# Layer 0 projections of a two-layer hybrid backbone: places for five rotary steps, a second bank for the conv values, another order of the row loads

**Profile.** How to read it: one execution, slowest core, us unless ns; L and a number is a source line. 1 busy time by engine, 2 the same in 40 slices (tenths; PEclk the granted TensorE clock), 3 DMA queues, 4 the chain that set the end, 5 groups by cost and what they waited for, 6 DMA issues and landing times.

```text
span 1259.3 us, 18979 instructions; the slowest of 8 cores (1244.5 to 1259.3 us)
## 1 busy us (share of the span) xinstructions
PE 1026.3 (81%) x6260; PEld 416.7 (33%) x6260; DVE 657.1 (52%) x877; ACT 699.7 (56%) x909; POOL 90.6 (7%) x139
## 2 busy tenths in 40 slices
PE   5767575866989999898888987599899999987873
PEld 1233232443323333232334444244343333322331
DVE  0437373554232332424367788652422868677676
ACT  2345353355979898897975564212224766765121
POOL 4110110000000000000000111200100000000011
PEclk9888787887999999999999998799899999988897
DMA  9981614247111111140311243612312123020455
GB/s 178 176 218 34 101 34 68 35 72 129 47 35 44 36 44 36 26 87 23 113 48 71 100 134 119 143 74 26 38 38 25 19 34 59 2 35 1 151 211 190
DMA packets 58331, 96.11 MB, mean 76 GB/s; under 512 B 17399, under 2 KB 39383, under 8 KB 57853
## 3 DMA queue, kind: packets, MB, share of 16 engines
q0 software_dynamic: 37648, 32.18, 18.1%
q1 hardware_dynamic: 20590, 62.72, 15.4%
HBM read 100.53 MB, written 16.81 MB: 93 GB/s over the span
## 4 chain that ended last, share of the span: by engine, by line
PE 49%; DVE 18%; issue 12%; DMA 10%; ACT 7%; POOL 1%; DVEq 1%; another core or an unknown queue 1%; SPq 0%; ACTq 0%; POOLq 0%
PE PS L742 6%; PE PS L1506 6%; DMA YT<-w_ada 5%; PE PS L753 5%; PE PS L758 4%; ACT ARENA L801 3%; PE PS L774 3%; PE PS L920 3%; PE PS L1485 3%; PE PS L1258 2%; PE PS L1266 2%; PE PS L1538 2%; PE PS L1518 2%; PE PS L469 2%; DVE ARENA L1181 2%
## 5 line engine op out<-in xcount | busy, mean ns | idle before, releaser
L801 ACT ACTIVATE ARENA<-PS 128x1024 bf16<-128x1024 f32 (+1 forms) x296 | 279.3, 1015 | 40.5 <-PE PS L742 39.1
L1596 ACT ACTIVATE ARENA<-PS 128x1024 bf16<-128x1024 f32 (+1 forms) x112 | 108.3, 996 | 55.9 <-PE PS L1518 55.8
L742 PE MATMUL PS<-ARENA 64*128 64x512 bf16 (+1 forms) x592 | 115.9, 389 | 16.0 <-ACT ARENA L801 9.2
L753 PE MATMUL PS<-ARENA 128*64 128x512 bf16 (+1 forms) x592 | 118.0, 395 | 9.3 <-DVE YT L815 9.3
L758 PE MATMUL PS<-ARENA 128*64 128x512 bf16 (+1 forms) x592 | 114.7, 383 | 5.9 <-DVE ARENA L811 5.5
L1506 PE MATMUL PS<-HT,W 128*128 128x512 bf16 (+1 forms) x416 | 95.8, 376 | 0.2 <-ACT ARENA L1574 0.2
L821 DVE TENSOR_SCALAR YT<-PS,VT 128x512 bf16<-128x512 f32 (+1 forms) x20 | 13.9, 697 | 143.4 <-PE PS L774 143.4
L920 PE MATMUL PS<-HT,W 128*128 128x512 bf16 (+1 forms) x320 | 69.1, 371 | 9.6 <-ACT ARENA L1003 5.5
L937 PE MATMUL PS<-ARENA,YT 128*128 128x512 bf16 x288 | 72.6, 407 | 3.5 <-DVE ARENA L1072 1.9
L1159 PE MATMUL PS<-W,YT 128*128 128x512 bf16 x256 | 60.1, 394 | 17.7 <-DVE ARENA L1181 11.3
L742 PEld LDWEIGHTS PS<-ARENA 64*128 64x128 bf16 x592 | 30.3, 93 | 126.4 <-issue 126.4
(11 more groups left out here) (203 smaller groups left out, 1619.4 us busy)
## 6 DMA issues: line engine op xcount, KB each, us to landing
YT<-w_ada POOLq DMA_DIRECT2D x12, 1024.0 KB, 10.6
XTB<-x SPq DMA_DIRECT2D x16, 512.0 KB, 6.2
xs<-ARENA SPq DMA_DIRECT2D x16, 512.0 KB, 3.0
out<-ARENA SPq DMA_DIRECT2D x16, 512.0 KB, 2.9
W<-w_in POOLq DMA_DIRECT2D x6, 1024.0 KB, 27.6
XTB<-xs SPq DMA_DIRECT2D x11, 512.0 KB, 4.0
ARENA<-ARENA SPq DMA_DIRECT2D x64, 82.7 KB, 2.1
ARENA<-x SPq DMA_DIRECT2D x10, 512.0 KB, 4.6
```

The source lines that it names most:

```text
L742: m = pe.matmul(PSt[n % 2][:, h * 512:h * 512 + qn], KT[64 * h:64 * (h + 1), kt * 128:(kt + 1) * 128], QT[64 * h:64 * (h + 1), p, q0:q0 + ...
L753: pe.matmul(bank(4 + u % 2)[64 * h:64 * (h + 1), 0:qn], VA0[:, kt, 128 * h:128 * h + 64], PTs[n % 4][:, h, 0:qn], start=first, stop=last)
L801: act.activation(PTs[n % 4][:, :, 0:qn], PSt[n % 2][:, :].rearrange("p (a n) -> p a n", a=2)[:, :, 0:qn], AF.Exp, scale=0.125).then_inc(at ...
L1596: act.activation(PT[n % 3][:, :, 0:used], PSt[n % 2][:, :].rearrange("p (h q) -> p h q", h=2)[:, :, 0:used], AF.Exp).then_inc(ne_a, 1)
```

**Old kernel.**

- time, median of 3 runs: 1309.48 us (1263.96 to 1350.36)
- profiled execution: its time / span of its slowest core: 1260.82 us / 1259.3 us
- spans of the 8 cores: 1244.5 to 1259.3 us
- granted TensorE clock, mean of a core: 0.920 to 0.933
- busy: PE, ACT, DVE, POOL: 1026.3, 699.7, 657.1, 90.6 us
- chain that ended last: PE 49%, DVE 18%, issue 12%, DMA 10%, ACT 7%

**Reference program.**

```python
shift, scale, gate = adaln(c[:, None, :], w_ada, b_ada)
h = rms_norm(x, norm_g) * (1 + scale) + shift          # the same for the context
u = h @ w_in                                           # 1024 -> 2816
a_val, a_gate = u[..., :512], u[..., 512:1024]
q, k, v, z = ...                                       # 512, 128, 128, 1024 wide
q = axial_rope(rms_norm(q, qn_g))                      # (a cos - b sin, a sin + b cos)
k = axial_rope(rms_norm(k, kn_g))
y_b = blocked_attn(q, k, v)                            # over context and latent keys
u = a_val * jax.nn.sigmoid(a_gate)                     # then a depthwise conv of 31 taps
...
```

**Modification.** The gain copies get five places (UQ), the swapped values and the 1/rms three each, in memory that is free at that time (the sigmoid buffers, the scratch of the squares, the two h tiles); waits guard the borrowed places. Conv values alternate between banks 1 and 4, and the rotary projections between banks 2 and 3 (before: 2, 3, 4). TensorE does each transpose about half a conv pair later, so the first conv pair, the first row and the second gate come ahead of the first transpose. In blocks 1 and 2, GpSimd issues the load of the block's second row after its first rstd instead of after its fourth.

```diff
     def act_square0(act, t):
+        if t >= 10 and t % 4 == 2:
+            act.wait_ge(px_out, 5 * ((t - 6) // 4 - 1) + 3)
     def dve_modulate0(dve, t):
+        if t >= 8 and t % 4 == 0:
+            dve.wait_ge(px_out, 5 * (t // 4 - 1))
     def pool_row_load(pool, r):
-        if r < 2:
+        if r == 0:
+    UQ = [SIGs[0], SIGs[1], NJUNK[:].bitcast(F32), T1s[0], T1s[1]]
+    XSQ = [XSs[0], XSs[1], HB0[0].bitcast(F32)]
+    RRQ = [RRs[0], RRs[1], HB0[1].bitcast(F32)]
+    VBANK = [1, 4]
     def pool_l0(pool):
             for t in range(4 * b + 6, min(4 * b + 10, NT)):
                 pool_rstd(pool, t, t)
-            if b >= 1:
+                if b >= 1 and t == 4 * b + 6:
+                    pool_row_load(pool, 2 * b - 1)
+            if b >= 3:
                 pool_row_load(pool, 2 * b - 1)
-                if b < 4:
-                    pool_row_load(pool, 2 * b)
+            if 1 <= b < 4:
+                pool_row_load(pool, 2 * b)
     def pe_l0(pe):
                 m.then_inc(cv_ag, 1)
+                if cc >= 1 and 4 * b + 3 + cc < NT:
+                    pe_transpose0(pe, 4 * b + 3 + cc)
-                if n > 0:
-                    pe.wait_ge(cv_glu, n)
+                if n > 1:
+                    pe.wait_ge(cv_glu, n - 1)
-                    m = pe.matmul(bank(1)[:, 0:bn], ...
+                    m = pe.matmul(bank(VBANK[n % 2])[:, 0:bn], ...
-                if 4 * b + 4 + cc < NT:
-                    pe_transpose0(pe, 4 * b + 4 + cc)
                 if b >= 1 and cc in (0, 3):
                     pe_row(pe, 2 * b - 2 + cc // 3)
+                if cc == 3 and 4 * b + 7 < NT:
+                    pe_transpose0(pe, 4 * b + 7)
-                if q >= 3:
-                    pe.wait_ge(px_u, q - 2)
+                if q >= 2:
+                    pe.wait_ge(px_u, q - 1)
-                    m = pe.matmul(bank(2 + q % 3)[:, 0:bn], ...
+                    m = pe.matmul(bank(2 + q % 2)[:, 0:bn], ...
     def act_l0(act):
-            if q >= 2:
-                act.wait_ge(px_out, q - 1)
+            if q % 5 < 2:
+                act.wait_ge(cv_glu, 4 * (q // 5) + 3 + q % 5)
+            elif q % 5 == 2:
+                act.wait_ge(nm_sq, min(4 * (q // 5) + 10, NT))
+            elif q >= 5:
+                act.wait_ge(px_out, q - 4)
-            act.activation(T1s[q % 2][:, 0:n], bank(2 + q % 3)[:, 0:n], AF.Copy, ...
+            act.activation(UQ[q % 5][:, 0:n], bank(2 + q % 2)[:, 0:n], AF.Copy, ...
         def rstd(q):
-            if q >= 2:
-                act.wait_ge(px_out, q - 1)
-            act.activation(RRs[q % 2][:, 0:n], ...
+            if q >= 3:
+                act.wait_ge(px_out, q - 2)
+            if q % 3 == 2:
+                act.wait_ge(nm_tr, min(4 * (q // 5) + 8, NT))
+            act.activation(RRQ[q % 3][:, 0:n], ...
+                if b > 0 and cc < 2:
+                    act.wait_ge(px_out, 5 * b - 4 + cc)
                 act.activation(SIGs[n % 2][:, 0:bn], bank(0)[:, 0:bn], AF.Sigmoid)...
-                if t < NT:
+                if cc >= 1 and t - 1 < NT:
+                    act_ht(act, t - 1, t - 1)
+                if cc == 3 and t < NT:
                     act_ht(act, t, t)
     def dve_l0(dve):
-            U, XS = T1s[q % 2][:, 0:bn], XSs[q % 2][:, 0:bn]
+            U, XS = UQ[q % 5][:, 0:bn], XSQ[q % 3][:, 0:bn]
             dve.wait_ge(px_u, q + 1)
+            if q % 3 == 2:
+                dve.wait_ge(nm_tr, min(4 * (q // 5) + 8, NT))
+            if q >= 3:
+                dve.wait_ge(px_out, q - 2)
             dve.stream_shuffle(XS, U, SWAP).then_inc(px_sh, 1)
```

More of the change, by code:

```diff
@@ L573, in pe_l0 @@
                 m.then_inc(cv_ag, 1)
+                if cc >= 1 and 4 * b + 3 + cc < NT:
+                    pe_transpose0(pe, 4 * b + 3 + cc)
                 if n == 0:
                     pe.wait_ge(d_w0, w0_at['conv'])
-                if n > 0:
-                    pe.wait_ge(cv_glu, n)
+                if n > 1:
+                    pe.wait_ge(cv_glu, n - 1)
                 for k in range(KC):
-                    m = pe.matmul(bank(1)[:, 0:bn], W0[:, k, cc * 128:(cc + 1) * 128], HT[:, k, b0:b0 + bn],
+                    m = pe.matmul(bank(VBANK[n % 2])[:, 0:bn], W0[:, k, cc * 128:(cc + 1) * 128], HT[:, k, b0:b0 + bn],
                                   start=(k == 0), stop=(k == KC - 1))
                 m.then_inc(cv_av, 1)
-                if 4 * b + 4 + cc < NT:
-                    pe_transpose0(pe, 4 * b + 4 + cc)
                 if b >= 1 and cc in (0, 3):
                     pe_row(pe, 2 * b - 2 + cc // 3)
+                if cc == 3 and 4 * b + 7 < NT:
+                    pe_transpose0(pe, 4 * b + 7)
             if b == 0:
@@ L591, in pe_l0 @@
                     pe.wait_ge(d_w1, w1_at['q0'])
-                if q >= 3:
-                    pe.wait_ge(px_u, q - 2)
+                if q >= 2:
+                    pe.wait_ge(px_u, q - 1)
                 for k in range(KC):
                     w = WKV[:, k, 0:128] if i == 0 else W1[:, k, (i - 1) * 128:i * 128]
-                    m = pe.matmul(bank(2 + q % 3)[:, 0:bn], w, HT[:, k, b0:b0 + bn], start=(k == 0), stop=(k == KC - 1))
+                    m = pe.matmul(bank(2 + q % 2)[:, 0:bn], w, HT[:, k, b0:b0 + bn], start=(k == 0), stop=(k == KC - 1))
                 m.then_inc(px_pe, 1)
@@ L615, in from_x @@
                 act.wait_ge(px_ms, q - 1)
-            act.activation(SQs[q % 2][:, 0:n], bank(2 + q % 3)[:, 0:n], AF.Square).then_inc(px_sq, 1)
-            if q >= 2:
-                act.wait_ge(px_out, q - 1)
+            act.activation(SQs[q % 2][:, 0:n], bank(2 + q % 2)[:, 0:n], AF.Square).then_inc(px_sq, 1)
+            if q % 5 < 2:
[4 more added lines that the diff above has]
+                act.wait_ge(px_out, q - 4)
             g = V_GQ if q % 5 > 0 else V_GK
-            act.activation(T1s[q % 2][:, 0:n], bank(2 + q % 3)[:, 0:n], AF.Copy, scale=VT[:, g:g + 1]).then_inc(px_u, 1)
+            act.activation(UQ[q % 5][:, 0:n], bank(2 + q % 2)[:, 0:n], AF.Copy, scale=VT[:, g:g + 1]).then_inc(px_u, 1)
         def rstd(q):
@@ L624, in rstd @@
             act.wait_ge(px_ms, q + 1)
-            if q >= 2:
-                act.wait_ge(px_out, q - 1)
-            act.activation(RRs[q % 2][:, 0:n], bank(6)[:, 0:n], AF.Ln, bias=EPSC[:]).then_inc(px_ln, 1)
+            if q >= 3:
+                act.wait_ge(px_out, q - 2)
+            if q % 3 == 2:
+                act.wait_ge(nm_tr, min(4 * (q // 5) + 8, NT))
+            act.activation(RRQ[q % 3][:, 0:n], bank(6)[:, 0:n], AF.Ln, bias=EPSC[:]).then_inc(px_ln, 1)
             act.wait_ge(px_ln, q + 1)
-            act.activation(RRs[q % 2][:, 0:n], RRs[q % 2][:, 0:n], AF.Exp, scale=-0.5).then_inc(px_r, 1)
+            act.activation(RRQ[q % 3][:, 0:n], RRQ[q % 3][:, 0:n], AF.Exp, scale=-0.5).then_inc(px_r, 1)
         for b, (b0, bn) in enumerate(BLOCKS):
@@ L677, in finish @@
             out = KT[:, b0:b0 + bn] if q % 5 == 0 else QT[:, q % 5 - 1, b0:b0 + bn]
-            dve.tensor_tensor(out, U, RRs[q % 2][:, 0:bn], op=ALU.mult).then_inc(px_out, 1)
+            dve.tensor_tensor(out, U, RRQ[q % 3][:, 0:bn], op=ALU.mult).then_inc(px_out, 1)
         for b, (b0, bn) in enumerate(BLOCKS):
@@ L687, in dve_l0 @@
                 dve.wait_ge(cv_av, n + 1)
-                dve.tensor_tensor(GLB[:, cc, pos:pos + bn], bank(1)[:, 0:bn], SIGs[n % 2][:, 0:bn], op=ALU.mult).then_inc(cv_glu, 1)
+                dve.tensor_tensor(GLB[:, cc, pos:pos + bn], bank(VBANK[n % 2])[:, 0:bn], SIGs[n % 2][:, 0:bn], op=ALU.mult).then_inc(cv_glu, 1)
                 if b >= 1 and cc in (0, 3):
```

**After the run.** New time over old: 0.9588, so faster.

| | before | changed |
|---|---|---|
| time, median (range) | 1286.72 us (1259.55 to 1350.36) | 1206.61 us (1202.15 to 1214.94) |
| ratio to the kernel before | | 0.9588, 95% interval 0.9561 to 0.9616 |
| profiled execution: span of the slowest core | 1259.3 us | 1204.7 us |
| median span of the 8 cores | 1248.9 us | 1199.95 us |
| granted TensorE clock, mean of a core | 0.920 to 0.933 | 0.938 to 0.946 |

The ratio leaves out the executions of before in which one die was granted a lower clock, so it is nearer to 1206.6 over 1260 us than to the quotient of the medians. It stands for some 52 us.

The account below looks back on a forecast made before the run. The prediction saw no engine full in layer 0's projections, the time lying in waits passed between engines. Its terms, 21 + 5 + 12 + 15 = 53 us, took 1260.8 us to about 1208; it named 1215 us, range 1190 to 1262.

Parts of the forecast that it names:

- The row loads: 21 us of waits and 5 us of low clock, 26 in all: Blocks 1 and 2: earlier loads remove TensorE's waits, 21 us, and the low clock after them, 5 us.
- Covers its flight of some 10 us: Block 2's row load goes out about 13 us sooner, covering its flight; the waits of blocks 1 and 2 go.
- The five places: 0.89 us a step, three gaps a block, 12 us: Rotary steps: VectorE's 0.89 us waits for gain copies go, about three in each of five blocks, 12 us.
- TensorE's order: 4 us in each of blocks 1 to 3 and half of 9.51 in block 4, 15 us: No TensorE stop at a block's first transpose; work moves under VectorE's rotary steps, some 15 us; called less sure.
- Attention starts as much earlier, and nothing behind it changes: After layer 0's projections: attention starts earlier by the time saved there, and everything behind it stays as it was.
- The way to "not faster": Row loads delay tile loads 10 us in two blocks, ScalarE stalls VectorE: about 1262 us; within 2% 0.10, slower 0.03.

**Why the prediction was right in its sum, and which of its terms were mis-sized.**

The main cause of the 52 us (ratio 0.9588 of some 1260 us) is that TensorE no longer waits for the second row load of blocks 1 and 2. With the old order of the loads put back alone the changed kernel lost 24.8 us (1232.7 instead of 1206.6 us), and with the new order alone the kernel before saved 21.6. The five places for the rotary steps are worth about as much: they added 20.0 us to the new order of the loads, and with two places the changed kernel lost 25.7 us. TensorE's new order, with the second bank for the conv values, is worth 10.3. By the intervals of the ratios each of these figures is uncertain by 4 to 6 us (an estimate: the half-widths added in squares), so the first two cannot be ranked.

*The row loads: 21 us of waits and 5 us of low clock, 26 in all.* Right in its mechanism and near in its size (21.6 and 24.8 us measured). The waits of 11.52 and 9.74 us are gone from the chain, and the row product behind them fell from 3.57 to 1.73 us. The granted clock was 0.50 of full speed where it took 3.57 us, the lower of the two levels (1.2 GHz), and 1.00 where it took 1.73 us (2.4 GHz); eight matmuls of 512 columns are 446 ns each in the first case and 216 ns in the second. TensorE had stood 12.48 us in block 1 and 10.85 us in block 2 before the slow ones. The matmuls of the two blocks, 189 in each, take 2.7 and 5.2 us less in the changed kernel. The Trainium skill, "TensorE: Matmul & The Clock Gate", section "Wait — 56ns, not 53.3ns?", gives 426.7 and 215.7 ns for back-to-back matmuls of that width at the two clocks; the trace agrees within 1 ns at the higher clock (216 ns) and lies 19 ns above it at the lower (446 ns).

*"Covers its flight of some 10 us".* This step, that the earlier load is over before TensorE needs it, held in the changed kernel, and in block 2 with the new load order alone, but not in block 1. Among the tile loads the flights grew: the seven row loads took 8.2 to 11.5 us before, 10.7 to 14.2 in the changed kernel, 16.4 and 18.2 us in block 1 with the load order alone and with two places. There TensorE still waited 5.0 and 7.4 us, and 3.6 us with TensorE's old order. Only with five places and the new order of TensorE does the load of block 1 leave so early (109.28 us) that even the longer flight is over in time.

*The five places: 0.89 us a step, three gaps a block, 12 us.* With two places ScalarE copies step q only when VectorE has finished step q-2, and VectorE then waits for the copy. This mechanism was right, and the rotary steps alone gave 14.2 us (96.06 to 81.83): swap follows swap after 3.52 instead of 4.51 us. As a term it was mis-sized: undoing the places cost 25.7 us, not 12. The prediction counted only VectorE's gaps. But the same ring held ScalarE, and TensorE behind it, to VectorE's pace until the block's end. Without it ScalarE came to the next block's squares sooner and TensorE to the row product that frees the slot, and the load that GpSimd issues after both went out at 109.28 us instead of 117.28. With the loads of rows 1, 3 and 7 left out, two places cost 16.3 us. The difference of 9 us, uncertain by some 7, is that hidden part; the traces of the projection stage put it at 12.0 (22.9 with the loads, 10.9 without).

*TensorE's order: 4 us in each of blocks 1 to 3 and half of 9.51 in block 4, 15 us.* This is the term that failed in the other direction. The reason given, that TensorE no longer stops at the first transpose of a block, did not come true: it stood 3.47 us there in each of blocks 1 to 3 before, and 4.46, 4.57 and 4.84 us in the changed kernel (7.4 to 7.9 with its old order put back). What moved is the first row and the second gate, which are done ahead of the stop. Undone, the order cost 7.1, 2.0 and 3.9 us in the conv parts of blocks 1 to 3, from VectorE's first scaling of a next tile to the block's first swap (13.0, where 12 were forecast), and nothing in block 4. The gain there, 3.6 us, came from the five places: with two places block 4's conv part was 5.9 us longer. The flight of its last load did not get off the chain either, 10.66 us instead of 9.51, though TensorE stood only 1.99 us for it instead of 4.79; it went out 4.1 us ahead of VectorE's first conv product of that block (225.86 and 229.95 us), where it had gone out with it (273.98 and 273.83).

*"Attention starts as much earlier, and nothing behind it changes".* Held: the projection stage is 49.3 us shorter on the profiled cores, and the median spans of the cores differ by 49.0.

*The way to "not faster", tile loads held up by row loads.* It is there, but small. The tile loads landed after 5.6 us in the middle and 9.3 at most instead of 3.9 and 4.7, and ScalarE waited 2.8 us in block 1 and 2.6 in block 2 for them. Without the loads of rows 1, 3 and 7 the conv parts of the two blocks were 0.8 and 1.8 us shorter. These 2.6 us are part of why blocks 1 and 2 gave 14.7 and 14.6 us in their conv parts and not the 18.0 and 16.2 that the terms add up to there.

So the 53 us forecast and the 52 measured agree in part by luck: errors cancel. (The 1215 us named with the sum lay 7 us above its 1208; the measured 1206.6 is nearer to the sum.) Built up from the kernel before, the parts are: loads 21.6 us (26 forecast), places 20.0 (0.9829 to 0.9670; 12 forecast), TensorE's order 10.3 (0.9670 to 0.9588; 15 forecast). Undone one at a time they cost 24.8, 25.7 and 10.3 us, 61 in all, so 9 us are counted twice: 3 between the order of the loads and the other two (21.6 alone, 24.8 undone), and 6 between the places and TensorE's order (20.0 without that order, 25.7 with it). Each of these overlaps is within the uncertainty of its ratios; what supports them is block 1, where TensorE waited for the load in each run that lacked at least one of the three parts (5.0, 7.4 and 3.6 us above, 12.81 with the old order of the loads).

**What to carry to other kernels.**

A ring of buffers between two engines can cost more than the gap that it shows: it also fixes when the producer, and everything that it or the engine before it triggers, may start on the next block, so price it by the loads and waits that hang on that start. A load that is issued behind unrelated waits in the same engine's program (here 13 us after its slot was free) is a good thing to move first, and its flight has to be taken as it is among the transfers it will now meet. Undo a change part by part and also build it up: where the undone losses sum to more than the gain (61 against 52 us here), some part may be needed by another; compare the excess with the uncertainty of the figures first.

**What the runs showed of the hardware that was not expected.**

A 1 MB load that GpSimd issued among the 0.5 MB tile loads of SyncE's queue was in flight for 14.2 us in the changed kernel and 18.2 us with two places, instead of 8.2 to 11.5; the tile loads of that block took up to 9.3 and 10.5 us instead of 4.7. With three of the row loads left out the tile loads were back at 3.4 to 4.8 us; that the tile loads slow the row load is seen only from their overlap in time. The Trainium skill, "DMA: Bandwidth & Descriptors", section "Issuing engines are not separate DMA queues", says that transfers run on the same 16 DMA engines and interleave whichever engine started them; the trace agrees, since both kinds of load took longer in the same stretch though each has an issuing engine of its own.
